# A hybrid decoder layer on eight cores: products moved off GpSimd, first expert weights in two parts, a split down projection and new slot orders

### What is the reference?

```python
h = rmsnorm(x, g_mix); proj = h @ w_in              # q | k | v | lx | lg, width 1792
attn = sliding_window_attention(rope(q), rope(k), v, sinks)   # window 128, 8 heads of 64
lx = causal_depthwise_conv(lx, conv_w, conv_b)
r, i = sigmoid(lx @ w_a + b_a), sigmoid(lx @ w_x + b_x)       # block-diagonal
log_a = -8 * r * softplus(-lam); a = exp(log_a)               # the decay
bterm = sqrt(1 - a * a) * i * lx
lru = scan(h_t = a_t * h_t-1 + bterm_t) * gelu(lg)
x = x + concat(rmsnorm(attn), rmsnorm(lru)) @ w_out
h2 = rmsnorm(x, g_ffn)
# MoE, 32 experts (4 groups of 8): top-1 group, top-2 experts in it, SwiGLU of width 512
x = x + sum over the token's two experts of w_tok * (silu(h2 @ w_gate) * (h2 @ w_up)) @ w_down
x = x + sigmoid(rmsnorm(x) @ w_ple_gate) * (p @ w_ple_proj)
return rmsnorm(x, g_final)
```

### Which lines change?

- The square of the decay (asq), a product on GpSimd, becomes a second exponential on ScalarE, with a doubled scale. The product bterm, the scaled h2 of the first eight tiles (now h2v for all sixteen) and the sums zadd of the tail go from GpSimd to VectorE.
- The eleven loads of the first experts, issued in slot 36, become six in slots 36 and 37 (experts 0 and 1); the other five are issued when all stores of h2 have landed.
- The down products of a step are issued in two halves with the next step's transposes between them; ScalarE's copies follow.
- The calls in the slot loops of all engines get new places, and some run a slot later: h2v, logit, load_r, ors, convc.

```diff
-                def down(s):
+                def down(s, h):
...
                 for s in range(NS):
                     gateup(s, 0)
+                    if s > 0:
+                        down(s - 1, 0)
                     if s + 1 < NS:
                         etrans(s + 1)
                     if s > 0:
-                        down(s - 1)
+                        down(s - 1, 1)
                     gateup(s, 1)
...
+                def asq(u):
+                    act.wait_ge(*l_ra.at(u))
...
+                    act.activation(M[u % 4], ra, AF.Exp, scale=der[:, u % 4, 1:2], bias=der[:, u % 4, 1:2]).then_inc(*l_a2.do(u))
...
                     silu(s, 0)
+                    if s > 0:
+                        ycopy(s - 1, 0)
                     if s + 1 < NS:
                         ehT(s + 1)
                     if s > 0:
-                        ycopy(s - 1, 0)
                         ycopy(s - 1, 1)
...
+                def bterm(u):
+                    dve.wait_ge(*l_sr.at(u // 2))
+                    dve.wait_ge(*l_uu.at(u))
+                    dve.tensor_tensor(U[u % 3], U[u % 3], M[u % 4], ALU.mult).then_inc(*l_bt.do(u))
...
+                    if 0 <= s - 26 < 16:
+                        h2v(s - 26)
...
-                    if 8 <= s - 25 < 16:
-                        h2v(s - 25)
...
+                def zadd(k):
...
+                    dve.tensor_tensor(xt[i][:, sl], xt[i][:, sl], sg[k % 4], ALU.add).then_inc(*z_add.do(k))
...
-                    pool.tensor_tensor(U[u % 3], U[u % 3], M[u % 4], ALU.mult).then_inc(*l_bt.do(u))
...
-                    pool.tensor_tensor(M[u % 4], A[u % 3], A[u % 3], ALU.mult).then_inc(*l_a2.do(u))
...
-                        pool.tensor_scalar(h2t, xr[i % 4][:, sl], sst[i % 4][:, 2:3], None, ALU.mult).then_inc(*t_ht.do(4 * i + q))
-                        pool.wait_ge(*t_ht.at(4 * i + q))
-                        pool.tensor_tensor(h2b[i % 2][:, sl], h2t, gbc2[:, sl], ALU.mult).then_inc(*t_hb.do(4 * i + q))
...
-                def first_experts():
-
-                    pool.wait_ge(*l_lg.at(15)); pool.wait_ge(*q_q.at(15)); pool.wait_ge(*q_kv.at(16)); pool.wait_ge(*q_tq.at(16))
-                    pool.wait_ge(*l_y.at(15)); pool.wait_ge(*l_st.at(31))
-                    for E in range(NWG):
-                        load_gu(E)
-                        if E < NWD:
-                            load_d(E)
+                def first_experts(k):
+
+                    if k == 0:
+                        pool.wait_ge(*l_lg.at(15)); pool.wait_ge(*q_q.at(15)); pool.wait_ge(*q_kv.at(16)); pool.wait_ge(*q_tq.at(16))
+                        pool.wait_ge(*l_y.at(15)); pool.wait_ge(*l_st.at(31))
+                    load_gu(k)
+                    load_d(k)
...
+                    if 0 <= s - 36 < 2:
+                        first_experts(s - 36)
...
+                pool.wait_ge(*h2S[0].at(7)); pool.wait_ge(*h2S[1].at(7))
+                load_gu(2); load_d(2); load_gu(3)
```

More of the change, by code:

```diff
@@ L206, in build @@
         posi = Z(17, I32); posf = Z(17); invf = Z(32)
-        state = Z(4); pre = [Z(6).rearrange("p (c j) -> p c j", c=2) for _ in range(3)]; h2t = Z(256); carry = Z(32).rearrange("p (b c j) -> p b c j", b=2, c=4)
+        state = Z(4); pre = [Z(6).rearrange("p (c j) -> p c j", c=2) for _ in range(3)];  carry = Z(32).rearrange("p (b c j) -> p b c j", b=2, c=4)
         ssn = [Z(3) for _ in range(4)]
@@ L303, in build @@
             ev("o_" + k) for k in ("r0", "rx", "r1", "r2", "at", "as", "ms", "rs", "ta", "aT", "oA", "xa", "oL", "xl")]
-        t_sq, t_ms, t_rs, t_ht, t_hb, t_hv, t_tf, t_c0, t_c1, t_mr, t_lg = [
-            ev("t_" + k) for k in ("sq", "ms", "rs", "ht", "hb", "hv", "tf", "c0", "c1", "mr", "lg")]
-        hb_done = lambda i: t_hb.at(4 * i + 3) if i < NHP else t_hv.at(2 * (i - NHP) + 1)
+        t_sq, t_ms, t_rs, t_hb, t_tf, t_c0, t_c1, t_mr, t_lg = [
+            ev("t_" + k) for k in ("sq", "ms", "rs", "hb", "tf", "c0", "c1", "mr", "lg")]
         d_v, d_s, d_t, d_oh, d_ohr, d_idx, d_ov = [ev("d_" + k) for k in ("v", "s", "t", "oh", "ohr", "idx", "ov")]
@@ L349, in build @@
         SB, TB, VB, KB = (4, 5), 6, 7, 1
-        NHP = 8
         with nc.Block() as block:
@@ L364, in load_r @@
                         sp.wait_ge(*t_sq.at(i - 4))
-                        sp.wait_ge(*hb_done(i - 4))
+                        sp.wait_ge(*t_hb.at(2 * (i - 4) + 1))
                         sp.wait_ge(*t_tf.at(2 * (i - 4) + 1))
@@ L376, in store_h @@
                 def store_h(i):
-                    sp.wait_ge(*hb_done(i))
+                    sp.wait_ge(*t_hb.at(2 * i + 1))
                     sp.dma_start(out=h2_d[i * P:(i + 1) * P, :], in_=h2b[i % 2]).then_inc(*h2S[i % 2].do(i // 2))
@@ L399, in sync @@
                         load_x(s + 8)
-                    if 0 <= s - 20 < 16:
-                        load_r(s - 20)
+                    if 0 <= s - 21 < 16:
+                        load_r(s - 21)
                     if 0 <= s - 24 < 16:
@@ L656, in tensor @@
                 for s in range(-4, 44):
+                    if 0 <= s - 18 < 16:
+                        score(s - 18, 0)
+                    if 0 <= s - 18 < 16:
+                        score(s - 18, 1)
                     if 0 <= s - 20 < 16:
@@ L660, in tensor @@
                         lx(s, 2)
+                    if 0 <= s - 19 < 16:
+                        attv(s - 19, 3)
                     if 0 <= s - 1 < 32:
@@ L668, in tensor @@
                         qproj(s - 16, 3)
[L669 to L672, removed]
                     if -1 <= s - 16 < 16:
                         kvproj(s - 16, 0)
+                    if 0 <= s - 18 < 16:
+                        score(s - 18, 3)
                     if 0 <= s - 22 < 16:
@@ L677, in tensor @@
                     if 0 <= s - 18 < 16:
-                        score(s - 18, 3)
+                        probT(s - 18, 1)
+                    if 0 <= s - 25 < 16:
+                        route(s - 25)
                     if (s - 23) % 4 == 0 and 0 <= (s - 23) // 4 < 4:
@@ L691, in tensor @@
                     if 0 <= s - 23 < 16:
+                        outL(s - 23, 0, 2)
+                    if 0 <= s - 23 < 16:
                         outL(s - 23, 1, 0)
-                    if 0 <= s - 18 < 16:
-                        attv(s - 18, 1)
                     if 0 <= s - 24 < 16:
@@ L697, in tensor @@
                     if 0 <= s - 18 < 16:
-                        attv(s - 18, 2)
+                        attv(s - 18, 1)
                     if 0 <= s - 18 < 16:
@@ L702, in tensor @@
                         kqT(s - 17, 2)
+                    if 0 <= s + 4 < 32:
+                        tr(s + 4, 3)
                     if 0 <= s - 24 < 16:
                         xtr(s - 24, 1, 0)
-                    if 0 <= s + 4 < 32:
-                        tr(s + 4, 3)
                     if 0 <= s - 18 < 16:
[L708 to L712, removed]
+                        attv(s - 18, 2)
                 def mm_rank(b, b2):
@@ L771, in gateup @@
                         ins.then_inc(*e_.do(2 * s + fp))
-                def down(s):
+                def down(s, h):
                     kind, j = STEPS[s]
                     wd_ = wds[j % NWD] if kind == "b" else wov_d
[L776 to L788, removed]
+                    if h == 0:
+                        pe.wait_ge(*e_hd.at(2 * s + 1))
+                        if kind == "b":
+                            ld, n = d_land(j)
+                            pe.wait_ge(*ld.at(n))
+                    for dh in range(2):
+                        k = 2 * s + h
+                        if k > 0:
+                            pe.wait_ge(*(e_ya if dh == 0 else e_yv).at(k - 1))
+                        for fc in range(4):
+                            ins = pe.matmul(bank(6 + dh), lhsT=hid[s % 2][:, fc, h * P:(h + 1) * P],
+                                            rhs=wd_[:, fc, dh * 512:(dh + 1) * 512], start=(fc == 0), stop=(fc == 3))
+                        ins.then_inc(*e_d.do(2 * k + dh))
                 def ptrans(i):
@@ L807, in tensor @@
                         ptrans(s - 8)
-                down(NS - 1)
+                down(NS - 1, 0)
+                down(NS - 1, 1)
                 def ztr(i):
@@ L878, in gate_a @@
                     if u >= 1:
-                        act.wait_ge(*l_ea.at(u - 1))
+                        act.wait_ge(*l_ea.at(u - 1)); act.wait_ge(*l_a2.at(u - 1))
                     act.activation(ra, bank(b), AF.Tanh, scale=0.5, bias=der[:, u % 4, 2:3]).then_inc(*l_ra.do(u))
@@ L892, in expa @@
                     act.activation(A[u % 3], ra, AF.Exp, scale=der[:, u % 4, 0:1], bias=der[:, u % 4, 0:1]).then_inc(*l_ea.do(u))
+                def asq(u):
+                    act.wait_ge(*l_ra.at(u))
+                    if u >= 4:
+                        act.wait_ge(*l_st.at(u - 4))
+                        if u >= 20:
```

(138 more changed lines are left out.)

18 lines of the change are left out of this document (removed).

### Where does the old version spend its time?

The page is one execution under the profiler, slowest core; times in us unless marked ns, Lnnn a source line. Parts: engine busy times, 40 slices in busy tenths (PEclk is TensorE's granted clock), DMA queues, the critical chain, the costliest instruction groups (busy, mean ns, idle before and its releaser), DMA issues.

```text
span 1481.5 us, 26088 instructions; the slowest of 8 cores (1450.0 to 1481.5 us)
## 1 busy us (share of the span) xinstructions
PE 1093.0 (74%) x7882; PEld 711.3 (48%) x7882; DVE 743.3 (50%) x1195; ACT 658.2 (44%) x1073; POOL 684.7 (46%) x842
## 2 busy tenths in 40 slices
PE   2545477789888887215979999989998999494872
PEld 1222234445555554204757667756775766362331
DVE  2888878789999864145112222212221222025994
ACT  3766657778776741000333333323332333134772
POOL 2466554446887632112334444434443444113996
PEclk9666678799999978555999999999999999797996
DMA  9987899988888439930599999998999899947632
GB/s 196 172 127 124 135 141 130 149 135 132 127 129 142 116 107 161 190 69 17 134 206 207 214 209 226 199 228 208 201 183 232 195 190 189 212 157 271 227 129 100
DMA packets 72374, 244.99 MB, mean 165 GB/s; under 512 B 23722, under 2 KB 30634, under 8 KB 53680
## 3 DMA queue, kind: packets, MB, share of 16 engines
q0 software_dynamic: 46288, 135.65, 57.2%
q1 hardware_dynamic: 25952, 107.67, 22.2%
HBM read 426.49 MB, written 104.86 MB: 359 GB/s over the span
## 4 chain that ended last, share of the span: by engine, by line
PE 41%; DMA 17%; DVE 16%; issue 12%; ACT 7%; POOL 5%; DVEq 1%; ACTq 0%; POOLq 0%; SPq 0%
PE ps L769 18%; DMA sb_R<-h2scr,sb_R 7%; PE ps L786 6%; DMA h2scr<-sb_R 5%; PE ps L487 4%; DVE sb_R L1168 4%; POOL sb_R L1923 3%; DMA sb_R<-wall,sb_R 2%; PE ps L747 2%; ACT sb_R L1050 2%; DMA sb_R<-w_in 2%; PE ps L618 2%; DVE sb_R L1259 1%; ACT sb_R L1063 1%; DVE sb_R L1164 1%
## 5 line engine op out<-in xcount | busy, mean ns | idle before, releaser
L769 PE MATMUL ps<-sb_R 128*128 128x256 bf16 x3008 | 352.6, 276 | 12.7 <-DMA sb_R<-wall,sb_R 10.3
L769 PEld LDWEIGHTS ps<-sb_R 128*128 128x128 bf16 x3008 | 296.1, 99 | 68.3 <-issue 14.1
L1877 POOL DMA_INDIRECT yscr<-sb_R x94 | 94.8, 1008 | 342.9 <-DVE sb_R L1616 267.3
L1608 DVE TENSOR_TENSOR sb_R<-sb_R,ps 128x512 bf16<-128x512 f32 x94 | 64.6, 688 | 302.7 <-PE ps L769 238.6
L786 PE MATMUL ps<-sb_R 128*128 128x512 bf16 x752 | 179.8, 381 | 33.8 <-ACT sb_R L1063 32.1
L1616 DVE COPY sb_R<-ps 128x512 f32<-128x512 f32 x94 | 65.1, 692 | 207.0 <-PE ps L786 186.5
L1056 ACT ACTIVATE sb_R<-ps 128x512 f32<-128x512 f32 x94 | 56.2, 598 | 229.8 <-PE ps L769 217.3
L1050 ACT COPY sb_R<-ps 128x1024 bf16<-128x1024 bf16 x94 | 91.0, 1015 | 150.4 <-PE ps L747 147.0
L786 PEld LDWEIGHTS ps<-sb_R 128*128 128x128 bf16 x752 | 68.2, 97 | 125.2 <-issue 59.9
L1862 POOL DMA_INDIRECT sb_R<-h2scr,sb_R x94 | 97.7, 1039 | 52.4 <-DVE sb_R L1589 27.3
L477 PE MATMUL ps<-sb_R 128*128 128x128 bf16 x256 | 30.1, 290 | 99.9 <-DVE sb_R L1153 70.4
(11 more groups left out here) (252 smaller groups left out, 2181.6 us busy)
## 6 DMA issues: line engine op xcount, KB each, us to landing
sb_R<-wall POOLq DMA_DIRECT2D x63, 1024.0 KB
wbf<-wall POOLq DMA_DIRECT2D x33, 1024.0 KB, 25.2
sb_R<-wbf SPq DMA_DIRECT2D x33, 1024.0 KB
sb_R<-xin SPq DMA_DIRECT2D x48, 512.0 KB, 11.7
sb_R<-yscr SPq DMA_DIRECT2D x16, 1024.0 KB, 5.9
xscr<-sb_R SPq DMA_DIRECT2D x16, 512.0 KB
sb_R<-xscr SPq DMA_DIRECT2D x16, 512.0 KB, 6.1
out<-sb_R SPq DMA_DIRECT2D x16, 512.0 KB, 2.7
```

The lines of the kernel that those rows point to most:

```text
L769: ins = pe.matmul(bank(b)[:, q * 256:(q + 1) * 256], lhsT=w_[:, c, f * P:(f + 1) * P], rhs=hTs[s % 2][:, c, :], start=(c == 0), stop=(c == 7))
L1877: pool.indirect_dma_start(y_d, bass.IndirectOffsetOnAxis(ap=didx[:, blk:blk + 1], axis=0), Yb[k % NY], None, bounds_check=breg(2 * T_OWN - ...
```

### How fast was the old version?

| what | value |
|---|---|
| median of 3 runs | 1481.53 us (1479.19 to 1507.07) |
| profiled execution | 1483.39 us, span 1481.5 us, slowest core 3 |
| cores | 1450.0 to 1481.5 us, mean granted clock 0.865 to 0.874 |
| busy | PE 1093.0, DVE 743.3, POOL 684.7, ACT 658.2 us |
| chain that ended last | PE 41%, DMA 17%, DVE 16%, issue 12%, ACT 7%, POOL 5% |
| of it, at DMA of h2 | store 5%, gather 7% |
| POOL, product of the recurrence (L1729) | x32, 43.5 us, 1361 ns each |
| POOL, sum of the tail (L1923) | x32, 51.4 us, 1625 ns each |
| DVE, 128x512 product into SBUF (L1608) | 688 ns each |

### Did it help?

New time over old: 0.9758, so faster.

The changed kernel took 1446.13 us (median; 1442.57 to 1466.85) beside 1481.65 us of the kernel before, a ratio of 0.9758 with a 95% interval of 0.9728 to 0.9787. The highest time, 1466.85 us, is of a run in a slower state, with a lower clock on three cores (0.850 to 0.861), and the ratio leaves such runs out. Its profiled execution took 1442.57 us, span 1440.9 us on the slowest core; the cores lie between 1420.6 and 1440.9 us, their granted clock between 0.868 and 0.879.

The account below looks back on a forecast made before the run. The prediction saw four differently bounded places, the largest being store waits behind expert loads at the end of mixing. Its sum was 1481.5 - 33 - 18 + 5 - 3 = 1432 us, range 1398 to 1466.

Parts of the forecast that it names:

- end of mixing: End of mixing: 79 us of waits behind stores of h2 shrink to some 43 us; 33 us saved.
- experts: Expert stage: TensorE's 31.5 us wait for ScalarE's copy nearly vanishes, part becoming waits for weights or gathers; 18 us saved.
- slots of mixing: Mixing: VectorE gains 34 us of work, about half falling into idle time of the first 16 slots; 5 us lost.
- tail: Tail: GpSimd loses 51.4 us of sums, VectorE gains about 22 us; 3 us saved.
- give-back: Mixing: with less GpSimd work beside it, VectorE's own SBUF operations should shorten; no separate size given.
- relief of GpSimd: Mixing: less GpSimd work beside VectorE should shorten VectorE's own SBUF operations; no separate size given.
- new bound: Tail: the bound changes engine, from GpSimd (103.40 of 132 us) to VectorE (100.11, gaining about 22); 3 us saved.

### Why was the prediction right, and where its terms were off?

The time before was 1481.5 us; 1432 us were predicted with a range of 1398 to 1466, and 1446 us were measured, 35 us faster. Direction and range held. The forecast sum was -33 (end of mixing), -18 (experts), +5 (slots of mixing), -3 (tail); the stages measured -25, -12, +12.5 and -9.4, as medians over the cores. Three terms were too favourable, by 6 to 8 us each, and the tail was too unfavourable by 6 us, so part of the closeness is luck: the errors cancel in part.

**The main cause is the first expert weights in two parts.** With this part alone in the kernel before, the time was 1442.9 us beside 1475.1 us, a ratio of 0.9758 (0.9681 to 0.9836), which is that of the whole change. It starts dispatch 34.5 us earlier: the drain, the stretch from the last convolution of the recurrence to dispatch, falls from 161 to 127 us, about the 33 us of the forecast. The other parts gain and lose as much: beside the kernel with this part alone, the changed kernel gains 12 us in the experts and 9 us in the tail and loses 13 us in the slots and 9 us in the drain. With all eleven loads at once in the changed kernel the drain was 19 us longer and the time 1461.0 us, so on top of the other parts this one is worth only 15 to 18 us (by the times, by the ratios). The mechanism was the forecast one: 11 MB of loads kept DMA busy while the last stores of h2, on which dispatch waits, stood behind them for 21.6, 29.6 and 27.9 us on the chain; with six loads ahead the waits were 21.7, 21.9 and 2.3 us. The Trainium skill says under "DMA: Bandwidth & Descriptors", section "Issuing engines are not separate DMA queues", that transfers of all issuing engines run on the same 16 DMA engines and interleave. The traces agree: the last store, from SyncE's queue, took 28 us beside loads from GpSimd's queue, and 2 us without them.

**The step that the forecast lacked: a ring of x tiles.** The changed kernel scales h2 a slot later, and only then the buffer of that x tile is free for the next load. In the drain this load starts in the slot that needs it. One such load, issued right behind the six expert loads, took 27.1 us, of which VectorE stood idle 24.4 us; two others, issued before the expert loads, took 4.6 and 5.7 us. So the drain is 136 us, not the 127 us of the two-part loads alone. With h2 and the load a slot earlier it was 126 us, but the waits moved to the stores of h2 (21.8 and 20.0 us), and the time of 1438.2 us (ratio 0.9737) is not clear of the changed kernel's. The six loads still bound this stretch, whichever transfer stands behind them.

**The loss in the slots of mixing was undersized, 5 us against 12.5.** The forecast put 34 us of added work on VectorE, half of it hidden, some of it given back by shorter operations. The give-back was real. VectorE's groups in the slots from 190 us to the last convolution (line, operation, shape, count, busy us, mean ns, idle before), kernel before:

```profile
L1264 DVE SCALAR_TENSOR_TENSOR sb_R<-sb_R 128x2 f32<-128x2 f32 x54 | 22.6, 419 | 7.5 <-DVE sb_R L1259 3.0
...
L1271 DVE TENSOR_TENSOR sb_R<-sb_R 128x8 f32<-128x8 f32 x13 | 8.2, 634 | 0.0
```

and after, with the two new products among them:

```profile
L1337 DVE SCALAR_TENSOR_TENSOR sb_R<-sb_R 128x512 bf16<-128x512 f32 x12 | 12.0, 1036 | 0.0
...
L1280 DVE SCALAR_TENSOR_TENSOR sb_R<-sb_R 128x2 f32<-128x2 f32 x54 | 10.5, 195 | 7.5 <-DVE sb_R L1275 2.9
L1199 DVE TENSOR_TENSOR sb_R<-sb_R 128x512 f32<-128x512 f32 x15 | 10.2, 683 | 0.0
...
L1287 DVE TENSOR_TENSOR sb_R<-sb_R 128x8 f32<-128x8 f32 x13 | 2.1, 160 | 0.0
```

The two tiny operations fell from 419 to 195 and from 634 to 160 ns, 18 us less, and the added products cost 12.0 + 10.2 = 22 us: VectorE is busy only 4.6 us longer (257.18 against 252.60 us). Only part of this comes from the relief of GpSimd that the forecast named. With the products moved alone, in the old orders, the first of the two took 305 ns; with the products on GpSimd, in the new orders, 253 ns.

But the loss sits elsewhere: on the slowest core the last seven slots, in which h2 tiles now fall to VectorE, take 153.7 us instead of 144.9, and with the products moved alone 155.3 us. With the products moved alone, VectorE's h2 group in the slots from 190 us on reads

```profile
L1335 DVE SCALAR_TENSOR_TENSOR sb_R<-sb_R 128x512 bf16<-128x512 f32 x14 | 9.8, 744 | 0.0
```

14 halves, 9.8 us, against 10.4 us lost in these seven slots, in which VectorE's busy time rises by about as much, from 131.99 to 141.58 us. So in the old orders the added work lay on the path there nearly whole. In the changed kernel VectorE's busy time in them rises by only 5.8 of the 8.8 us lost. Another 7.9 us come from one slot in which VectorE stood still for a load of x, issued a slot later than before (start, length, instruction; in brackets the idle time before it and what ended it):

```profile
331.59 0.75 DVE L1308 SCALAR_TENSOR_TENSOR sb_R<-ps,sb_R 128x512 f32<-128x512 f32 x1 [8.34 <-DMA sb_R<-xin]
```

With h2 and this load a slot earlier the wait went, but the next seven slots took 8.5 us more, in which VectorE waited 10.5 us, instead of 2.4, for TensorE's products of the attention with its output weights. The moved products alone made the kernel slower, 1482.3 us (ratio 1.0044), although they shorten the tail. The new orders cost time without them, too: with the products back on GpSimd the last seven slots took 159.4 us, though VectorE was busy only 129.80 us in them, and from 190 to 492 us it waited

```profile
DVE sb_R L1296 <- DMA sb_R<-xin: 12.7, 2, 7.3
DVE sb_R L1296 <- PE ps L618: 9.4, 6, 3.5
```

for loads of x and for the same products of TensorE (us in total, times, longest). Orders and products each delay the last convolution alone, by 17 and 11.5 us, and together by 12.5 us; how much of that belongs to either stays open.

**The expert stage gave 12 us of 18.** Waits of TensorE (us in total, times, longest), before:

```profile
PE ps L747 <- DMA sb_R<-h2scr,sb_R: 32.3, 5, 20.5
PE ps L786 <- ACT sb_R L1063: 32.1, 43, 2.0
PE ps L769 <- DMA sb_R<-wall,sb_R: 10.3, 3, 5.3
```

and after:

```profile
PE ps L744 <- DMA sb_R<-h2scr,sb_R: 41.6, 10, 19.6
PE ps L766 <- DMA sb_R<-wall,sb_R: 13.7, 4, 6.8
```

The 32.1 us for ScalarE's copy vanish; gathers wait 9.3 us and weights 3.4 us more, and on this core the stage is 20 us shorter, 628 instead of 648 us. As forecast, a part of the gain turned into waits for DMA. With the down products whole the copy wait was back at 31.3 us and the kernel at 1456.7 us, ratio 0.986; the stage was 8 us longer.

**The tail gave 9.4 us instead of 3.** The forecast added 22 us to VectorE's 100 and called it the new bound. The groups that set it, before:

```profile
L1923 POOL TENSOR_TENSOR sb_R<-sb_R 128x512 f32<-128x512 f32 x32 | 51.4, 1625 | 0.0
...
L1635 DVE SCALAR_TENSOR_TENSOR sb_R<-sb_R 128x1024 f32<-128x1024 f32 x16 | 30.9, 1931 | 7.5 <-DMA sb_R<-yscr 7.5
L1637 DVE SCALAR_TENSOR_TENSOR sb_R<-sb_R 128x1024 f32<-128x1024 f32 x16 | 27.9, 1747 | 1.7
```

and after:

```profile
L1676 DVE TENSOR_TENSOR sb_R<-sb_R 128x512 f32<-128x512 f32 x32 | 22.0, 687 | 1.5 <-DVE sb_R L1668 1.2 <-ACT sb_R L1101 0.2
...
L1657 DVE SCALAR_TENSOR_TENSOR sb_R<-sb_R 128x1024 f32<-128x1024 f32 x16 | 20.6, 1285 | 1.7
L1655 DVE SCALAR_TENSOR_TENSOR sb_R<-sb_R 128x1024 f32<-128x1024 f32 x16 | 20.5, 1279 | 8.2 <-DMA sb_R<-yscr 8.2
```

The 32 sums take 687 ns on VectorE instead of 1625 on GpSimd, and the sums of the experts' results, untouched by the change, fall from 1931 and 1747 to 1279 and 1285 ns with GpSimd's sums gone. VectorE's busy time stays where it was, 103.56 us beside 104.61. With the products moved alone the tail was 127 us and the two sums took 1281 and 1286 ns; with them back on GpSimd it was 136 us and they took 1931 and 1747 ns again. The forecast counted this relief for mixing and forgot it here. The Trainium skill says under "SBUF — State Buffer", section "Who interferes with whom", that a VectorE instruction with two SBUF inputs contends with a GpSimd instruction that reads SBUF; these rows agree, with 460 to 650 ns on operations of 1280.

### What carries over to other kernels?

Look for bulk loads issued early "to have them in time": what they delay is whatever small transfer the next stage waits for, and moving five of eleven loads behind it, alone, was worth as much as the whole change. A gain by one part need not add to the next: on top of the other parts it was worth about half, in part because a late load of x stood in the same place. When a consumer of a ring buffer moves a slot later, the refill moves too, and here, in the short slots at the end, it landed on the path. Moving work between VectorE and GpSimd changes the time of operations that were not moved, so compare durations and stage lengths, not sums of busy time.

### What was not expected of the hardware?

A VectorE operation on 2 elements per partition took 419 ns on average in the kernel before, 305 ns with the products off GpSimd, 253 ns with the products on GpSimd in the new orders, and 195 ns with both; one on 8 elements 634, 370, 307 and 160 ns. So the order of the work shortened them at least as much as taking products off GpSimd did; why is not shown. Such short operations were lengthened far more in proportion than the tail's long ones (1931 against 1279 ns), which came and went with GpSimd's sums in both orders.
